# Three experts at a time on four narrow tiles, the fourth at a loaded address

## The edit

The experts are taken in ten triples and one last pair, in an order that takes one expert of each group in turn. A triple has four tiles of 32 columns: tiles 1 to 3 are slots 0 to 31 of its three experts, and tile 0 is slots 32 to 63 of the one that has more than 32 tokens; its weights are read at an address that TensorE loads from a table made in the routing. The last two experts keep 64 slots each. A unit has three pieces of 1 MB, one for each expert (two in the last set), and goes through a ring of four places; the units are numbered through, 6 a set, and unit 4 (the first down unit) goes to spare memory. Units 0 to 3 are loaded during the mixers. The loops of SyncE and TensorE over the pairs are written out. The branch for what doesn't fit is kept, with its limits changed.

```diff
@@ -63,10 +63,34 @@
-SLOTS = 64
-PAIRS = N_EXPERTS // 2
-UNITS = 6
-UNIT = 4096
+TILE = 32
+TRIPLES = 10
+SETS = TRIPLES + 1
+PIECE = 2048
+UNIT = 3 * PIECE
+RING = 4
+UNITS = 6 * SETS
+LATE = 4
+def members(t):
+    return range(3 * t, 3 * t + 3) if t < TRIPLES else range(3 * TRIPLES, N_EXPERTS)
+def expert(k):
+    return k % N_COARSE * PER_GROUP + k // N_COARSE
+def home(n):
+    return n if n < LATE else (n - LATE - 1) % RING
+def occupant(n):
+    return max(m for m in range(n) if m != LATE and home(m) == home(n))
+def arrived(n):
+    return sum(16 * len(members(m // 6)) for m in range(n + 1) if m != LATE and home(m) == home(n))
...
@@ -361,8 +384,13 @@
+        C = work[:, 14, 64:128].rearrange("p (b e) -> p b e", b=TB)
+        KEY = work[:, 14, 160:224].rearrange("p (b e) -> p b e", b=TB)
+        KEY4, C4 = (rt[:, a:a + 4 * TB * (SETS + 1)].rearrange("p (b t x) -> p b t x", b=TB, x=4) for a in (128, 224))
+        chosen, over = rt[:, 320:352], rt[:, 352:384]
+        held = rt[:, 384:448].rearrange("p (b e) -> p b e", b=TB)
+        step = rt[0:1, 448:448 + 2 * TRIPLES]
+        step_i = rt[0:1, 480:480 + TRIPLES + 1].bitcast(I32)
...
@@ -380,13 +408,20 @@
-        def unit_w(u, ab):
-            return ring[:, u * UNIT + ab * 2048:u * UNIT + (ab + 1) * 2048]
-        def extra_w(u, ab):
-            if u == 0:
-                return early[:, ab * 2048:(ab + 1) * 2048]
-            return (spread[:, 5632:7680], w(4, 4))[ab]
+        def piece(n, x):
+            if n == LATE:
+                a = (5632, 8192, 10240)[x]
+                return spread[:, a:a + PIECE]
+            a = home(n) * UNIT + x * PIECE
+            return ring[:, a:a + PIECE]
+        def piece_cols(n, x, a, b):
+            return piece(n, x)[:, a:b]
+        def chosen_cols(n, steps, a, b):
+            if n == LATE:
+                return spread[:, bass.ds(steps + (5632 + a), b - a)]
+            return ring[:, bass.ds(steps + (home(n) * UNIT + a), b - a)]
...
@@ -406,15 +441,16 @@
-            def load_unit(u, e):
-                for ab in range(2):
+            def load_unit(n):
+                t, u = n // 6, n % 6
+                for x, k in enumerate(members(t)):
                     src = (wg_d, wg_d, wu_d, wu_d, wd_d, wd_d)[u]
-                    sp.dma_start(unit_w(u, ab), src[e + ab, :, (u % 2) * 2048:(u % 2 + 1) * 2048]).then_inc(unit_full[u], 16)
-            for u in range(UNITS):
-                sp.wait_ge(proj_mm, min(2 * u + 2, 11))
-                load_unit(u, 0)
+                    sp.dma_start(piece(n, x), src[expert(k), :, (u % 2) * PIECE:(u % 2 + 1) * PIECE]).then_inc(
+                        late_full if n == LATE else unit_full[home(n)], 16)
+            for n in range(LATE):
+                sp.wait_ge(proj_mm, min(3 * n + 3, 11))
+                load_unit(n)
...
             sp.wait_ge(wo_mm, 4)
-            for u in range(2):
-                for ab in range(2):
-                    if (u, ab) == (1, 1):
-                        sp.wait_ge(logit_mm, 2)
-                    sp.dma_start(extra_w(u, ab), wg_d[2 + ab, :, u * 2048:(u + 1) * 2048]).then_inc(extra_full[u], 16)
-            for u in range(2):
-                sp.wait_ge(unit_free[u], 1)
-                load_unit(u, 4)
-            for i in (1, 2):
-                for u in range(2, UNITS):
-                    sp.wait_ge(unit_free[u], i)
-                    load_unit(u, 2 * i)
-            with sp.Fori(3, PAIRS) as i:
-                for u in range(UNITS):
-                    sp.wait_ge(unit_free[u], i)
-                    load_unit(u, 2 * i)
-            sp.wait_ge(routed, 2)
+            load_unit(LATE)
+            for n in range(LATE + 1, UNITS):
+                sp.wait_ge(unit_used[occupant(n) % 6], occupant(n) // 6 + 1)
+                load_unit(n)
...
-            def pair(i, which=None):
-                def products(bank, u0):
-                    for u in (u0, u0 + 1):
-                        extra = u < 2 and which == 1
-                        if extra:
-                            pe.wait_ge(extra_full[u], 32)
-                        elif u < 2 and which != 0:
-                            pe.wait_ge(unit_full[u], i * 32)
-                        else:
-                            pe.wait_ge(unit_full[u], i * 32 + 32)
-                        for cc in range(4):
-                            c = (u - u0) * 4 + cc
-                            for ab in range(2):
-                                m_ = mm(bank[64 * ab:64 * ab + 64, :], xg[:, c, 64 * ab:64 * ab + 64],
-                                        (extra_w(u, ab) if extra else unit_w(u, ab))[:, cc * 512:(cc + 1) * 512],
-                                        start=c == 0, stop=c == DC - 1)
-                        m_.then_inc(unit_free[u], 1)
-                pe.wait_ge(xg_kept, i * 2 + 2)
-                pe.wait_ge(ht_k, i + 1)
-                products(gB, 0)
-                if which != 0:
-                    pe.wait_ge(y_k, i * 2 + 2)
-                    pe.wait_ge(pwt_k, i + 1)
+            def products(bank, t, u0, steps, late=None):
+                for u in (u0, u0 + 1):
+                    n = 6 * t + u
+                    pe.wait_ge(*((late_full, 48) if n == LATE else (unit_full[home(n)], arrived(n))))
+                    for cc in range(4 if u < 4 else 2):
+                        for half in range(1 if u < 4 else 2):
+                            out_bank = bank if u < 4 else bank[half]
+                            c = (u - u0) * (4 if u < 4 else 2) + cc
+                            a = cc * 512 if u < 4 else cc * 1024 + half * 512
+                            lhs, last = (xg, DC - 1) if u < 4 else (hT, FC - 1)
+                            if t < TRIPLES:
+                                for k in range(4):
+                                    rows = slice(TILE * k, TILE * k + TILE)
+                                    wt = chosen_cols(n, late if n == LATE else steps, a, a + 512) if k == 0 else piece_cols(n, k - 1, a, a + 512)
+                                    m_ = mm(out_bank[rows, :], lhs[:, c, rows], wt, start=c == 0, stop=c == last, tile_position=(0, TILE * k))
+                            else:
+                                for k in range(2):
+                                    rows = slice(2 * TILE * k, 2 * TILE * k + 2 * TILE)
+                                    m_ = mm(out_bank[rows, :], lhs[:, c, rows], piece_cols(n, k, a, a + 512), start=c == 0, stop=c == last)
+                    m_.then_inc(unit_used[u], 1)
+            def experts(t):
+                steps = late = None
+                if t < TRIPLES:
+                    steps = pe.value_load(step_i[:, t:t + 1], min_val=0, max_val=2 * PIECE)
+                    late = pe.value_load(step_i[:, TRIPLES:TRIPLES + 1], min_val=0, max_val=10240 - 5632) if t == 0 else steps
+                pe.wait_ge(xg_kept, t * 2 + 2)
+                pe.wait_ge(ht_k, t + 1)
+                products(gB, t, 0, steps)
+                if t:
+                    pe.wait_ge(y_k, t * 2 + 2)
+                    pe.wait_ge(pwt_k, t + 1)
                     scatter()
-                products(uB, 2)
-                if which != PAIRS - 1:
-                    pe.wait_ge(p_ready, i + 2)
+                products(uB, t, 2, steps)
+                if t < SETS - 1:
+                    pe.wait_ge(p_ready, t + 2)
                     gather()
 
-                pe.wait_ge(h_k, i + 1)
+                pe.wait_ge(h_k, t + 1)
                 for c in range(FC):
                     m_ = pe.transpose(gB[:, c * P:(c + 1) * P], hb_c[:, c, :], ident[:, :])
                 m_.then_inc(ht_mm, 1)
-                pe.wait_ge(pw_ready, i + 1)
+                pe.wait_ge(pw_ready, t + 1)
                 for tb in range(TB):
                     m_ = pe.transpose(uB[:, tb * P:(tb + 1) * P], PW[:, tb, :], ident[:, :])
                 m_.then_inc(pwt_mm, 1)
-                pe.wait_ge(ht_k, i + 2)
-                if which != PAIRS - 1:
-                    pe.wait_ge(xg_kept, i * 2 + 4)
-                for u in (4, 5):
-                    pe.wait_ge(unit_full[u], i * 32 + 32)
-                    for cc in range(2):
-                        c = (u - 4) * 2 + cc
-                        for n in range(2):
-                            for ab in range(2):
-                                m_ = mm((d0, d1)[n][64 * ab:64 * ab + 64, :], hT[:, c, 64 * ab:64 * ab + 64],
-                                        unit_w(u, ab)[:, cc * 1024 + n * 512:cc * 1024 + (n + 1) * 512], start=c == 0, stop=c == FC - 1)
-                    m_.then_inc(unit_free[u], 1)
-            pair(0, 0)
-            pair(1, 1)
-            with pe.Fori(2, PAIRS - 1) as i:
-                pair(i)
-            pair(PAIRS - 1, PAIRS - 1)
-            pe.wait_ge(y_k, 2 * PAIRS + 2)
-            pe.wait_ge(pwt_k, PAIRS + 1)
+                pe.wait_ge(ht_k, t + 2)
+                if t < SETS - 1:
+                    pe.wait_ge(xg_kept, t * 2 + 4)
```

(144 more changed lines are left out.)

## The program it belongs to

```python
# h: (1, 256, 1024), 4 groups of 8 experts, D_EXPERT 512
gsel = jnp.argmax(coarse, axis=-1)
top_v, top_i = lax.top_k(fine_sel, 2)
w_top = p_g * jax.nn.softmax(top_v, axis=-1)
expert_ids = gsel[:, None] * 8 + top_i
...
for e in range(32):
    he = jax.nn.silu(xt @ w_gate[e]) * (xt @ w_up[e])
    y = y + combine[:, e:e + 1] * (he @ w_down[e])
```

## Baseline

| | |
|---|---|
| time, median of 3 runs (lowest, highest) | 752.73 us (751.23, 753.05) |
| the profiled execution: its time, its span | 751.5 us, 749.8 us |
| granted TensorE clock, mean of the span | 0.964 |
| TensorE matmuls, busy | 667.6 us (89%), x4004 |
| VectorE, ScalarE, busy | 246.9 us, 120.6 us |
| moved by all queues | 223.02 MB |
| chain that ended last | TensorE 75%, VectorE 19% |

### One profiled run, no edit

How to read it: one execution, slowest core, us unless ns; L and a number is a source line. 1 busy time by engine, 2 the same in 40 slices (tenths; PEclk the granted TensorE clock), 3 DMA queues, 4 the chain that set the end, 5 groups by cost and what they waited for, 6 DMA issues and landing times.

```text
span 749.8 us, 9739 instructions
## 1 busy us (share of the span) xinstructions
PE 667.6 (89%) x4004; PEld 361.5 (48%) x4004; DVE 246.9 (33%) x466; ACT 120.6 (16%) x214; POOL 40.5 (5%) x69
## 2 busy tenths in 40 slices
PE   0999998448679799999999999999999999999995
PEld 0888886336444544434434344354344443543431
DVE  7984579966862601101111011011011110110113
ACT  2123421005501401001010010010000100100103
POOL 2250004320000000000000000000000000000000
PEclk9999999768889899999999999999999999999999
DMA  8934206005102649699999999999999999999941
GB/s 337 385 143 181 104 10 227 29 7 219 57 1 65 225 175 422 272 377 417 423 420 420 423 421 422 422 420 422 422 422 422 421 423 421 421 424 421 422 175 57
DMA packets 32298, 223.02 MB, mean 297 GB/s; under 512 B 3600, under 2 KB 3728, under 8 KB 6288
## 3 DMA queue, kind: packets, MB, share of 16 engines
q1 hardware_dynamic: 32272, 222.65, 72.7%
HBM read 221.59 MB, written 1.05 MB: 297 GB/s over the span
## 4 chain that ended last, share of the span: by engine, by line
PE 75%; DVE 19%; ACT 2%; issue 2%; DMA 1%; SPq 0%; DVEq 0%; ACTq 0%
PE banks L957 30%; PE banks L992 15%; PE banks L929 8%; PE banks L936 7%; PE banks L599 6%; PE banks L811 3%; DVE spread L1470 2%; DVE spread L1756 1%; PE banks L977 1%; DMA xs<-in_xT 1%; DVE spread L1482 1%; DVE spread L1483 1%; DVE spread L1477 1%; DVE spread L1476 1%; PE banks L715 1%
## 5 line engine op out<-in xcount | busy, mean ns | idle before, releaser
L957 PE MATMUL banks<-ring,spread 128*64 128x512 f32 x992 | 219.1, 594 | 1.2 <-ACT spread L1230 1.2
L957 PEld LDWEIGHTS banks<-ring,spread 128*64 128x64 f32 x992 | 75.9, 137 | 139.1 <-issue 137.8
L992 PE MATMUL banks<-ring,spread 128*64 128x512 f32 x512 | 113.4, 594 | 11.5 <-DVE spread L1756 11.5
L1734 DVE TENSOR_TENSOR spread<-kept_hq,work 128x256 f32<-128x256 f32 x33 | 13.9, 420 | 218.4 <-PE banks L957 212.7
L599 PE MATMUL banks<-xs,ring 128*128 128x256 f32 x352 | 80.3, 387 | 5.5 <-DVE xs L1334 5.5
L992 PEld LDWEIGHTS banks<-ring,spread 128*64 128x64 f32 x512 | 41.0, 137 | 73.6 <-issue 58.7
L599 PEld LDWEIGHTS banks<-xs,ring 128*128 128x128 f32 x352 | 67.3, 193 | 17.9 <-issue 8.8
L1754 DVE TENSOR_TENSOR spread<-banks,spread 128x512 f32<-128x512 f32 x16 | 16.9, 1058 | 150.2 <-PE banks L957 150.2
L936 PE MATMUL banks<-spread 128*128 128x512 f32 x128 | 59.2, 605 | 1.2 <-ACT spread L1242 1.2
L929 PE MATMUL banks<-spread,sml 128*128 128x128 f32 x256 | 52.1, 286 | 2.2 <-DVE flag_i L1741 2.2
L1230 ACT COPY spread<-banks 128x512 f32<-128x512 f32 x32 | 17.2, 589 | 212.2 <-PE banks L929 212.2
(11 more groups left out here) (373 smaller groups left out, 531.4 us busy)
## 6 DMA issues: line engine op xcount, KB each, us to landing
ring<-in_w_up SPq DMA_DIRECT2D x64, 1024.0 KB, 10.5
ring<-in_w_down SPq DMA_DIRECT2D x64, 1024.0 KB, 8.3
ring<-in_w_gate SPq DMA_DIRECT2D x60, 1024.0 KB, 11.1
ring<-in_w_in SPq DMA_DIRECT2D x11, 1024.0 KB, 18.7
spread<-in_w_out SPq DMA_DIRECT2D x1, 4096.0 KB, 13.9
early<-in_w_gate SPq DMA_DIRECT2D x2, 1024.0 KB, 6.1
xs<-in_xT SPq DMA_DIRECT2D x2, 512.0 KB, 5.6
xs<-in_x SPq DMA_DIRECT2D x1, 1024.0 KB, 5.0
```

Source lines behind the costliest of these rows:

```text
L957: m_ = mm(bank[64 * ab:64 * ab + 64, :], xg[:, c, 64 * ab:64 * ab + 64], (extra_w(u, ab) if extra else unit_w(u, ab))[:, cc * 512:(cc + 1) ...
L992: m_ = mm((d0, d1)[n][64 * ab:64 * ab + 64, :], hT[:, c, 64 * ab:64 * ab + 64], unit_w(u, ab)[:, cc * 1024 + n * 512:cc * 1024 + (n + 1) * ...
```

## Timing with the edit

Change in run time: -1.6%.

The changed kernel takes 739.5 us (median of 4 runs, 738.65 to 740.7), the kernel before 752.08 us; the ratio is 0.9835, with a 95% interval of 0.9819 to 0.9851. The forecast was 736 us, with a range of 728 to 746. The profiled execution took 738.65 us, with a span of 736.9 us.

A forecast was written before the change was run, and what follows sets the result against it. Transfers alone were to bound the expert stage: data from 275.5 us plus 440 us of loading, last byte at 715 us, then half a down phase, copy and ending to 731 us, 2 us for clock: 733 us span, 736 us measured (728 to 746).

The forecast's parts named there:

- the four narrow tiles run side by side: Expert-stage product phases: four tiles of 32 columns overlap as two of 64 do, so a triple costs TensorE about 30 us.
- 422 GB/s is the most the transfers give: Expert-stage weight loads: 422 GB/s is their highest rate, so a triple's 18.9 MB take 44.7 us.
- The start: First load into a freed ring place: routing's added VectorE operations cost about 2 us; data flows from 275.5 us.
- the landing of the last weights: End of the expert stage: the last weight byte is in at 715 us, after 440 us for 185.6 MB.
- a lower clock: End of the kernel: gaps in TensorE's work may lower its granted clock, adding 2 us, for a span of 733 us.
- The rival on the other side: Expert stage: no tile overlap or a 1.2 GHz clock, over 51 us a triple, about 830 us; chance of slower 0.09.

## Afterwards

### Why the prediction was right, and where its sum was off

**Main cause: the kernel before was held by two things at once, and the change lifted only one.** Its expert stage asked TensorE for 29.8 us a pair, and the 12.6 MB of a pair take the same 29.8 us at the 422 GB/s that the transfers give. Three experts in the TensorE time of two took TensorE off the path, but the bytes stayed. So five of sixteen rounds of TensorE work went, and the kernel gained only 1.65% (752.08 to 739.5 us; ratio 0.9835, 0.9819 to 0.9851). Two runs show it. With the third piece of each triple not loaded (from the sixth unit on) and TensorE's work unchanged, the changed kernel took 607.24 us, and a triple 29.6 us in place of the 45 us that its 18.9 MB take. With the scatters left out of the kernel before, 55 us less of TensorE work on its path, it took 735.7 us and still 29.8 us a pair at 422 GB/s: TensorE waited for weights instead.

**Where the 12.9 us of the span came from**, worked out from the traces. Counted as if at full rate from its first byte, the data of the ring began to flow at 273.5 us before and 275.6 us after: 2.1 us lost. The bytes still to load are 184.5 MB at 422 GB/s before (437.3 us) and 185.6 MB at 421 GB/s after (440.9 us): 3.6 us lost. The last byte was in at 720.1 us before; after, the bytes would have been in at 717.1 us had the rate held to the end. What the bytes at full rate don't explain of these times is standstill: 9.3 us before (most of it around 306 us, while a place waited for TensorE) and 0.6 us after, 8.7 us won. Behind the last byte, TensorE and the end of the kernel took 29.7 us before and 19.8 us after: 9.9 us won. Together -12.9 us. The rows of the kernel before for its standstill and its last byte:

```profile
306.00:308.00 2.00, 2.00 (x12) 0.64 (x10) 0.00 (x0) 0.00 (x0) 0.00 (x0) 1.00 0.00 0
719.00:720.00 1.00, 1.00 (x4) 0.52 (x3) 0.00 (x0) 0.00 (x0) 0.00 (x0) 1.00 0.97 393
720.00:721.00 1.00, 1.00 (x3) 0.20 (x2) 0.00 (x0) 0.00 (x0) 0.00 (x0) 1.00 0.14 57
```

**That the four narrow tiles run side by side** was right: half a phase of 32 matmuls with 32 columns takes 3.64 us, 16 matmuls with 64 columns take 3.65 us, and the 8 matmuls of a scatter, with 128 columns, take 3.70 us. One tile in four has a loaded address. The Trainium skill, "TensorEngine Tiling (Array Packing)", section "Theoretical Speedup", has up to 4x for a small dimension of up to 32 and up to 2x for up to 64; the trace agrees.

**That 422 GB/s is the most the transfers give** was right for loads of this kind, 1 MB each and issued by SyncE: all five kernels of this study, with quite different TensorE work, ran at 421 or 422 GB/s in the middle of the stage, also where TensorE waited for weights. The Trainium skill, "DMA: Bandwidth & Descriptors", section "Bandwidth", gives 425 GB/s for a load of 16 MB from HBM, issued by GpSimd, with the neighbouring core idle. The trace agrees within 1%. The same section says that for transfers between HBM and SBUF about 358 GB/s per core binds, and elsewhere that this is what each of two cores gets when both stream; the 421 to 422 GB/s of these traces lie above it.

**The start** was right in size and half right in cause. The prediction put about 2 us on more small VectorE operations in the routing; the first load into a freed place is issued at 273.97 us, not 271.69 us. Of these 2.3 us, 0.9 us is the later start of the first gather (262.26 us, not 261.37 us): the longer routing adds 1.3 us (3.0 us instead of 1.6 us from its slot numbers to the gather), and what lies ahead of it ended 0.45 us earlier. Most of the rest is the clock: after a wait of 3.6 us (2.2 us before) TensorE was granted 0.60 of its full clock from 262 to 270 us, against 0.80 before, and the gather took longer.

**The step that was off is the landing of the last weights.** The prediction let the last byte land at 715 us and half a down phase, a copy and the last scatter follow it, which gives a span of 731 us. It put 2 us on this for a lower clock: 733 us, measured 736.9 us. The clock was at its full level from 702 to 725 us, so the 2 us were not needed, and that they covered a third of the miss is luck. The mis-sized term of the sum is the landing: the last unit was complete at 720.9 us, not at 715 us, and TensorE came to it at about 721.6 us.

The delay was there before the last unit. The second gate unit of the last set has four units of 2.1 MB behind it, so by the prediction's sum it should have landed at 715 - 4 x 5.0 = 695 us. It landed at 701.1 us. From there TensorE ran 24.0 us without a wait for weights (to 725.2 us), and 11.7 us followed to the end. The four units behind it were complete 2.3, 0.9, 2.1 and 0.8 us before TensorE came to them, so at the end the transfers and TensorE are nearly even. A run with 9 us of TensorE's work left out of the last set agrees: it took 737.5 us and gained nothing behind the second gate unit (36.2 us to the end, 35.8 us in the full kernel). 5.2 us of it became waits for the up units, and the down phase took 9.40 us in place of 7.09 us, at a clock of 0.50 until about 719 us.

Of the 6 us of delay about 1 us is 421 instead of 422 GB/s, 0.6 us is standstill, and 0.5 us is the rounding of 715.5 us to 715 us. The largest part, 3.9 us, is that the 16 engines that carry the transfers don't finish a unit together. After 701.1 us only 6.75 MB still came in, but the four units behind have 8.39 MB; so 1.64 MB of them, 3.9 us at full rate, had been moved ahead of the last bytes of the unit that TensorE waited for. The trace has a time for each engine's share: for a unit of the last set, the last engine was done 5.4 us after the first. On average the engines were done 3.2 us before the last one; the other 0.7 us is not accounted for. In the kernel before, the distance from first to last was 1.4 us, and there the flow ended within 1 us, while here it ran out from 422 to 98 GB/s between 714 and 720 us. The Trainium skill, "DMA: Bandwidth & Descriptors", section "Why a DMA increments its semaphore by 16 and not by 1", says that the engines finish independently and that only the full count means that all data is there. The trace agrees: TensorE started on the second gate unit when the last of its engines was done, at 701.1 us.

**Why the engines drift apart** is argued from the traces, and no run tested it. In the changed kernel the distance between first and last engine was 1.0 us for the first unit that went into a freed place (284 us), 1.9 us for the next, 2.5 us from 301 us on, 3.4 us from 458 us, 3.9 us from 488 us, 5.0 us from 639 us and 5.4 us from 669 us. Each of the last four steps came 2 to 5 us after a load of instructions (at 453.7, 484.3, 636.3 and 665.0 us), which kept its engine busy for 1.1 us. The change writes out the loops of SyncE and TensorE, and with it the loads of instructions (packets, MB, share) became more, before and after:

```profile
q8 instruction: 19, 0.31, 0.2%
q8 instruction: 35, 0.57, 0.3%
```

From 275 to 720 us the changed kernel had 20 of them, at intervals, and the kernel before had four from 273 to 720 us, with none from 345 to 715 us; its distance stayed between 1.4 and 1.9 us over that stretch. By estimate, 16 more loads of 1.1 us on one of 16 engines each are 1.1 us of all the transfers, as much as the step from 422 to 421 GB/s costs. The other kernels fit: the one with a third fewer bytes, also with its loops written out, had 4.4 us at its end although it had no more than 8 MB queued, and the kernel before without its scatters, with loops, had 2.1 us although its TensorE waited for weights too. Which engine a load of instructions fell on was not read, and the changed kernel with its loops kept was not run.

**The rival on the other side** was a triple of over 51 us of TensorE and a time of about 830 us, because the four tiles don't overlap or because gaps pull the clock to 1.2 GHz. The gaps came true in part and cost nothing in the middle of the stage. There TensorE waits up to 4.0 us for a unit and is then often granted half its clock (0.50 from 520 to 522 us), so that half a phase takes 5.3 to 6.6 us instead of 3.64 us. But a triple has 45 us of transfers and 30 us of work, and the transfers never paused: 421 GB/s throughout.

### What to carry to other kernels

When a profile shows the bounding engine busy without waits, look at the transfers too: bytes per round over the highest rate seen in the trace is a second limit, and here both were 29.8 us. A saving on one of two equal limits brings the edges only, the early standstill and the run behind the last byte. Sum the end of such a kernel twice, by the transfers and by the work of the last round from its first unit on, and let a unit land with its slowest engine, which was 3.9 us behind the mean flow here. Where loops are written out, count the loads of instructions too: they use the same engines as the weights.

### What the hardware showed beyond what I expected

- Matmuls at a loaded address beside fixed ones cost nothing that the trace shows: 32 records, a quarter of them at a loaded address, in 3.64 us.
- With up to 12 MB queued, the landing of the unit that the last set waited for lagged the mean flow by 3.9 us, and the flow ran out over 6 us; in the kernel before it fell from 393 to 57 GB/s within 1 us.
- The 16 engines drifted apart in steps of 0.4 to 1.1 us over a long stream without a pause: 1.0 us from first to last at 284 us, 5.4 us from 669 us on.
- Gaps of 2.3 to 4.0 us were followed by half the clock in some cases (5.3 us for 32 matmuls after 2.30 us) and not in others (3.64 us after 4.01 us at 427 us). What decides this was not tried.
